# A hybrid decoder trunk: SSD decay rows spread over the partitions by DMA in place of one-hot matmuls

**Profile.** How to read it: one execution, slowest core, us unless ns; L and a number is a source line. 1 busy time by engine, 2 the same in 40 slices (tenths; PEclk the granted TensorE clock), 3 DMA queues, 4 the chain that set the end, 5 groups by cost and what they waited for, 6 DMA issues and landing times.

```text
span 1299.5 us, 24457 instructions
## 1 busy us (share of the span) xinstructions
PE 1283.9 (99%) x8540; PEld 1182.1 (91%) x8540; DVE 994.6 (77%) x1556; ACT 756.3 (58%) x1354; POOL 219.7 (17%) x276
## 2 busy tenths in 40 slices
PE   8999999999999999999999999999999999999997
PEld 7888889999999888888888888999999999888886
DVE  5888767687767888768888678999887767788754
ACT  6656554355555555545556447778865656555642
POOL 2433110122001111111111102024401201111111
PEclk9999999999999999999999999999999999999999
DMA  7666645555545656655557645444445545555760
GB/s 238 209 188 198 221 153 177 180 181 179 147 144 170 190 190 209 209 164 163 190 183 229 200 150 176 156 151 136 131 131 194 181 145 161 167 190 189 227 199 33
DMA packets 60553, 228.35 MB, mean 176 GB/s; under 512 B 6848, under 2 KB 7360, under 8 KB 60352
## 3 DMA queue, kind: packets, MB, share of 16 engines
q1 hardware_dynamic: 60048, 226.60, 54.9%
q10 hardware_dynamic: 432, 0.79, 0.2%
HBM read 226.31 MB, written 1.05 MB: 175 GB/s over the span
## 4 chain that ended last, share of the span: by engine, by line
PE 88%; DVE 7%; ACT 2%; issue 1%; DMA 1%; POOL 0%; SPq 0%; DVEq 0%; ACTq 0%; POOLq 0%
PE bank L1294 88%; DVE w_lo L748 3%; DVE acc L751 2%; ACT w_hi L374 1%; DMA raw<-w_gu 1%; DVE t L748 1%; ACT xd L374 0%; POOL ssq L1202 0%; DVE m L748 0%; DVE a L751 0%; DVE y L748 0%; PE bank L1443 0%; ACT acc L625 0%; DVE cb L748 0%; PE bank L1391 0%
## 5 line engine op out<-in xcount | busy, mean ns | idle before, releaser
L748 DVE TENSOR_TENSOR w_lo<-raw,w_hi 128x1024 fp32r<-128x1024 f32 (+2 forms) x403 | 521.1, 1296 | 37.4 <-ACT w_hi L374 35.9
L1294 PE MATMUL bank<-h,w_hi 128*128 128x512 f32 (+1 forms) x2056 | 474.7, 360 | 2.9 <-DVE w_lo L748 2.4
L374 ACT ACTIVATE w_hi<-raw 128x1024 fp32r<-128x1024 f32 (+2 forms) x403 | 442.9, 1100 | 49.3 <-PE bank L1294 46.9
L1294 PEld LDWEIGHTS bank<-h,w_hi 128*128 128x128 f32 x2056 | 354.6, 190 | 49.5 <-issue 1.7
L1294 PE MATMUL bank<-a,w_hi 128*128 128x256 f32 (+1 forms) x1856 | 383.9, 326 | 0.2 <-DVE w_lo L748 0.2
L1294 PEld LDWEIGHTS bank<-a,w_hi 128*128 128x128 f32 x1856 | 307.8, 190 | 24.9 <-DVE w_lo L748 0.4
L1294 PE MATMUL bank<-h,w_lo 128*128 128x256 f32 x1736 | 290.4, 283 | 0.0
L1294 PEld LDWEIGHTS bank<-h,w_lo 128*128 128x128 f32 x1736 | 256.4, 191 | 14.3
L1294 PE MATMUL bank<-a,w_lo 128*128 128x256 f32 x1280 | 257.3, 283 | 0.0
L374 ACT ACTIVATE corr<-bank 128x256 f32<-128x256 f32 x209 | 80.1, 384 | 261.1 <-PE bank L1294 261.1
L1294 PEld LDWEIGHTS bank<-a,w_lo 128*128 128x128 f32 x1280 | 203.2, 191 | 5.0
(11 more groups left out here) (195 smaller groups left out, 1119.7 us busy)
## 6 DMA issues: line engine op xcount, KB each, us to landing
raw<-w_gu SPq DMA_DIRECT2D x174, 512.0 KB, 3.5
raw<-w_down SPq DMA_DIRECT2D x64, 704.0 KB, 4.1
raw<-w_xbc SPq DMA_DIRECT2D x32, 512.0 KB, 3.5
raw<-w_conv_in SPq DMA_DIRECT2D x24, 512.0 KB, 4.2
raw<-w_q SPq DMA_DIRECT2D x16, 512.0 KB, 4.2
raw<-w_k SPq DMA_DIRECT2D x16, 512.0 KB, 3.5
raw<-w_v SPq DMA_DIRECT2D x16, 512.0 KB, 3.5
raw<-w_o SPq DMA_DIRECT2D x16, 512.0 KB, 3.5
```

Source lines behind the costliest of these rows:

```text
L374: return nc.scalar.activation(out, in_, ACT.Copy, scale=scale)
L748: return nc.vector.tensor_tensor(out, a, b, op)
L1294: return nc.tensor.matmul(out, lhs, rhs, start=start, stop=stop, skip_group_check=check)
```

**Timings so far.**

- time, median of 3 runs: 1301.43 us (1301.17 to 1301.54)
- the profiled execution: 1301.25 us, span 1299.5 us
- TensorE busy: 1283.9 us (99%)
- VectorE busy: 994.6 us (77%)
- ScalarE busy: 756.3 us (58%)
- chain that ended last: TensorE 88%, VectorE 7%
- moved by DMA: 228.35 MB, mean 176 GB/s
- queue of the weight loads: 54.9% of 16 engines' span
- split of a 128x1024 unit, mean: ScalarE 1.10 us, VectorE 1.30 us

**Computes.**

```python
def _segsum_exp(a_cum):
    """a_cum (..., Q) -> (..., Q, Q) with exp(a_cum[l] - a_cum[s]) for s <= l, else 0."""
    q = a_cum.shape[-1]
    diff = a_cum[..., :, None] - a_cum[..., None, :]
    mask = jnp.tril(jnp.ones((q, q), dtype=bool))
    return jnp.exp(jnp.where(mask, diff, -jnp.inf))
...
    da = (dt * a).reshape(bsz, nc, SSD_CHUNK, SSD_GROUPS, SSD_HPG)
    da = da.transpose(0, 3, 4, 1, 2)
    a_cum = jnp.cumsum(da, axis=-1)
...
    decay = _segsum_exp(a_cum)
    cb = jnp.einsum("bclgn,bcsgn->bgcls", cm, bm)
    y_diag = jnp.einsum("bgcls,bgrcls,bcsgrp->bclgrp", cb, decay, xdt)
```

**Modification.** The row copy of the cumulative decays (32 heads by 256 positions) is written in full fp32 to a scratch tensor `rows_d` in memory by ScalarE's DMA queue. SyncE, between its loads of z, waits for that store and issues eight broadcasting transfers of 2 x 512 values to all 128 partitions, straight into `decay`. VectorE adds `nacum` and takes the minimum in place. The one-hot matmuls, the three-part split of the rows, the constant `pick` and TensorE's wait ahead of the first group are gone; the differences are scheduled in steps 7 to 14 of z (two pairs of heads each), and the eight normalised inputs two a step in steps 4 to 7.

```diff
-        rows = over("rows", [P, SEQ], F32R)
+        rows = over("rows", [P, SEQ])
...
-        DECAY_BANKS = (5, 6, 4, 7)
+        SPREAD_FIRST = 9
 
         def decays_by(s):
 
-            return 0 if s < 5 else min(PAIRS, s - 4 if s < 12 else 2 * s - 15)
+            return min(PAIRS, max(0, 2 * (s - 5)))
...
+            def load_z():
+
+                for s in range(16):
+                    load(first["z"] + s, w_z[s])
+                    for g in range(GROUPS):
+                        if s == min(SPREAD_FIRST + g, 15):
+                            if g == 0:
+                                sp.wait_ge(rows_out, 16)
+                            source = rows_d[:, HPG * g:HPG * g + HPG, :].rearrange("c h i -> c (h i)")
+                            sp.dma_start(decay[:, g], source.unsqueeze(0).broadcast_to((P, 2, HPG * CHUNK))).then_inc(spread_in[g], 16)
+
...
                     if s == 4:
                         act.wait_ge(acum_ready, 2)
-                        copy(rows[:, :], bank[7][:, 0:SEQ]).then_inc(row_hi, 1)
-                        act.wait_ge(row_rest, 1)
-                        copy(rows[0:2 * H, :], acc[0][0:2 * H, :]).then_inc(row_lo, 1)
+                        copy(rows[0:H, :], bank[7][0:H, 0:SEQ]).then_inc(rows_ready, 1)
+                        act.wait_ge(rows_ready, 1)
+                        nc.scalar.dma_start(rows_d.rearrange("c h i -> h c i"),
+                                            rows[0:H, :].rearrange("h (c i) -> h c i", c=2)).then_inc(rows_out, 16)
...
-            copy(pick[:, :], cst[:, C_PICK:C_PICK + SSD_HEADS]).then_inc(consts, 1)
...
-                dve.wait_ge(row_hi, 1)
-                rest_of(acc[0][:, :], bank[7][:, 0:SEQ], rows[:, :]).then_inc(row_rest, 1)
-                dve.wait_ge(row_lo, 1)
-                rest_of(rows[H:2 * H, :], acc[0][H:2 * H, :], rows[H:2 * H, :]).then_inc(rows_ready, 1)
 
             def diffs(j):
 
                 g, r0 = j // 2, j % 2 * 2
-                dve.wait_ge(l_done, j + 1)
-                for r in range(2):
-                    hd = g * HPG + r0 + r
+                dve.wait_ge(spread_in[g], 16)
+                for r in range(r0, r0 + 2):
+                    hd = g * HPG + r
                     for c in range(2):
-                        ins = nc.vector.tensor_scalar(decay[:, g, c, (r0 + r) * P:(r0 + r) * P + P],
-                                                      bank[DECAY_BANKS[j % 4]][:, (2 * r + c) * P:(2 * r + c) * P + P],
-                                                      d["nacum"][:, c, hd:hd + 1], 0.0, ALU.add, ALU.min)
+                        part = decay[:, g, c, r * P:r * P + P]
+                        ins = nc.vector.tensor_scalar(part, part, d["nacum"][:, c, hd:hd + 1], 0.0, ALU.add, ALU.min)
                 ins.then_inc(diff_ready, 1)
...
-                    if 4 <= s < 4 + KT:
-                        k = s - 4
+                    for k in range(2 * (s - 4), 2 * (s - 3)) if 4 <= s < 8 else ():
                         stt(normed[k], x[:, k, :], gain(NORM_MIX1, k), rms[:, :]).then_inc(normed_ready, 1)
...
-            def decays(j):
-
-                g, r0 = j // 2, j % 2 * 2
-                if j == 0:
-                    pe.wait_ge(consts, 1)
-                    pe.wait_ge(rows_ready, 1)
-                if j == 2:
-                    pe.wait_ge(rms_ready, SS_INDEX[NORM_MIX1] + 1)
-                at_least(pe, diff_ready, j - 3)
-                for r in range(2):
-                    hd = g * HPG + r0 + r
-                    ins = mm(bank[DECAY_BANKS[j % 4]][:, r * SEQ:r * SEQ + SEQ], pick[:, hd:hd + 1].broadcast_to((P, P)), rows[:, :], True, True)
-                ins.then_inc(l_done, 1)
...
-                    while lcount < decays_by(s):
-                        decays(lcount)
-                        lcount += 1
...
-                        if t == 0:
-                            for j in range(lcount, PAIRS):
-                                decays(j)
...
-                        if g == 0:
-                            pe.wait_ge(diff_ready, PAIRS)
...
+    rows_d = nc.dram_tensor("rows_d", (2, SSD_HEADS, CHUNK), F32, kind="Internal").ap()
```

More of the change, by code:

```diff
@@ L63 @@
 C_TRI = C_DSKIP + SSD_HEADS
-C_PICK = C_TRI + P
-C_ALL = C_PICK + SSD_HEADS
+C_ALL = C_TRI + P
 NORM_MIX0, NORM_XA0, NORM_MIX1, NORM_XA1, NORM_FINAL, NORM_MEM = 1, 2, 5, 6, 8, 9
@@ L93, in trunk @@
 def trunk(nc, x_t, mem_t, small, w_gu, w_down, w_conv_in, w_conv_out, w_z, w_xbc, w_dt, w_ssd_out,
-          w_q, w_k, w_v, w_o, out_t):
+          w_q, w_k, w_v, w_o, out_t, rows_d):
     first, uses, n_units = plan()
@@ L152, in trunk @@
         ones = sb("ones", [P, P])
-        pick = sb("pick", [P, SSD_HEADS], F32R)
         ssq, sq = sb("ssq", [P, SEQ]), [sb(f"sq{i}", [P, SEQ]) for i in range(3)]
@@ L209, in trunk @@
         ss_done, rms_n_ready, spread_done, rms_ready = (sem(n) for n in ("ss_done", "rms_n_ready", "spread_done", "rms_ready"))
-        consts = sem("consts")
         ones_set, pads_set = sem("ones_set"), sem("pads_set")
@@ L220, in trunk @@
         acum_done, acum_ready, acum_exp, dsd_ready = sem("acum_done"), sem("acum_ready"), sem("acum_exp"), sem("dsd_ready")
-        row_hi, row_rest, row_lo, rows_ready = (sem(n) for n in ("row_hi", "row_rest", "row_lo", "rows_ready"))
-        l_done, diff_ready, decay_ready = sem("l_done"), sem("diff_ready"), sem("decay_ready")
+        rows_ready, rows_out = sem("rows_ready"), sem("rows_out")
+        spread_in = [sem(f"spread_in{g}") for g in range(GROUPS)]
+        diff_ready, decay_ready = sem("diff_ready"), sem("decay_ready")
         normed_ready, nhi_ready, nh_ready = sem("normed_ready"), sem("nhi_ready"), sem("nh_ready")
@@ L349, in _ @@
             sources = {"gu": w_gu, "down": w_down, "q": w_q, "k": w_k, "v": w_v, "o": w_o}
-            whole = {"conv_in": w_conv_in, "conv_out": w_conv_out, "z": w_z, "xbc": w_xbc, "ssd_out": w_ssd_out}
+            whole = {"conv_in": w_conv_in, "conv_out": w_conv_out, "xbc": w_xbc, "ssd_out": w_ssd_out}
             for name, units, _ in PHASES:
@@ L353, in _ @@
                     load(first["dt"], w_dt[0])
+                elif name == "z":
+                    load_z()
                 elif name in whole:
@@ L1563, in ssd @@
                 nd, nz = first["dt"], first["z"]
-                lcount = 0
                 h_now = (h_ready, H_FIRST[NORM_MIX1])
@@ L1751 @@
         _rows(t["ssd_dt_bias"][0]), _rows(t["ssd_a_log"][0]), _rows(t["ssd_d_skip"][0]),
-        upper, np.concatenate([np.tile(np.eye(SSD_HEADS, dtype=np.float32), (3, 1)), np.zeros((P - 3 * SSD_HEADS, SSD_HEADS), np.float32)])],
+        upper],
         axis=1)
@@ L1774 @@
     out = nc.dram_tensor("out_t", (P, 2, D_MODEL), F32, kind="ExternalOutput").ap()
-    trunk(nc, *args, out)
+    rows_d = nc.dram_tensor("rows_d", (2, SSD_HEADS, CHUNK), F32, kind="Internal").ap()
+    trunk(nc, *args, out, rows_d)
     got = run_bass_kernel_spmd(nc, [arrays], core_ids=[0]).results[0]["out_t"]
```

**Effect.** New time over old: 0.9978, so close to no change.

The changed kernel takes 1298.11 us (median of 11 runs, 1296.72 to 1299.27); the kernel before, beside it, 1301.16 us (11 runs, 1300.25 to 1301.54). The ratio is 0.9978, 95% interval 0.9970 to 0.9985: 3.0 us faster. The profiled execution took 1298.78 us, with a span of 1297.0 us.

The account below looks back on a forecast made before the run. The z stage was taken as bound by TensorE, busy without idle gap. From 1301.4 us, 3.7 us of removed matmuls came off and 0.2 us of stall was added: 1297.9 us, between 1297.0 and 1303.5 us.

Parts of the forecast that it names:

- The price of a matmul: TensorE in the z stage: each one-hot matmul holds it about 0.117 us, so removing 32 saves 3.7 us.
- The forecast stall: TensorE at the first xbc matmul: its load just arrives, with 0.2 us of stall allowed.
- Lighter work: VectorE in the z stage, off the path: busy too, it gets lighter work, given no price.
- The sum of the transfers: Load queue from 790 us: eight broadcasts, six z loads, first xbc load, 15 x 1.6 us, landing near 816 us.
- the rate assumed: Load queue: 512 KB costs about 1.6 us of transfer above a fixed 1.9 us, for broadcasts and loads alike.
- The strongest way to the other side: Broadcasts move at half rate, 3.2 us each; xbc load 12.8 us later, 1310.5 us; slower by over 0.2% had 0.18.

**Why the prediction was right, and which steps of it missed.**

The main cause of the 3.0 us (1301.16 to 1298.11): 32 one-hot matmuls of 128x256, worth 3.7 to 4.0 us, went from an engine that had no idle time there, and 1.6 us of that was lost again. Put back into the changed kernel with other operands and no reader, they gave 1300.69 us, beside 1300.62 of the kernel before on the same chip. Left out of the kernel before, with VectorE's work lightened and TensorE's waits for the differences taken out, they made the stretch from the dt unit to the first xbc matmul 49.2 us in place of 53.1. The three-part split of the rows had stayed in that run, so its removal has no part in the gain that shows.

**The price of a matmul held.** Four of them stood in 0.47 us, so 0.117 us each and 3.7 us for 32, by the starts and not by the recorded 0.28 us. Three runs in which TensorE had no new wait in that stretch, each by another way (broadcasts begun one load later, half of the differences left out, matmuls left out of the kernel before beside lighter differences), have it 3.96 us shorter (53.12 us against 49.15 to 49.17): 0.124 us each, 6% more than estimated. Against the changed kernel with 32 matmuls put back (52.94 us) it is 3.8 us, or 0.118 us each.

**The forecast stall was too small, and in the wrong place.** The forecast allowed 0.2 us, where the first xbc load would arrive last. In the trace of the changed kernel the stretch is 50.74 us long, so 1.6 us of the 3.96 were lost. TensorE's idle time is 0.83 us of that: twice in z, at 810.44 and 813.73 us (0.34 and 0.28 us), and 0.21 us at 819.68 in front of xbc; by the starts of the matmuls the three places cost 1.3 us, and the first matmul behind each is slower by some 0.1 us, which makes up the rest. Each time TensorE had been waiting for VectorE's split, and no load was late at these places. The late ones were those of z units 10 and 11. Unit 10 was issued at 789.39 us in place of 785.56, because SyncE stood 7.5 us at its wait for the store of the rows, and then came behind the first broadcast; unit 11, at 790.37, came behind the second. ScalarE could use them only at 796.05 and 800.94 us and stood 7.0 us for them. The sum had no term for SyncE's wait: it counted when the last load would arrive and not when each one was due. With the broadcasts begun one load later, and so also the wait for the store, and with the same bytes and work, ScalarE's waits fell to 1.4 us, TensorE had no wait, and the kernel took 1296.74 us beside 1300.62.

**VectorE got no price, and should have.** "Lighter work" was true: a difference takes 1.65 / 8 = 0.21 us out of SBUF in place, and 2.15 / 8 = 0.27 us out of PSUM before. But eight of them and a split now stood in each of eight steps, 1.65 to 2.64 us and 1.2 us beside TensorE's 2.75 us, so that VectorE, once behind, could not catch up. With half of the differences left out ScalarE still waited 7.1 us for the two loads, and TensorE for nothing. With the matmuls alone left out of the kernel before, and with the differences out of PSUM and TensorE's waits for them kept, the gain was 1.8 us; what the lighter work alone is worth is not shown, as no run changed it without those waits.

**The sum of the transfers held, though not for its reasons.** 15 x 1.6 us was to be over at 816 us. The first xbc load was issued at 806.73 us, 3.2 us later than before, and landed 8.5 us after that, at 815.2 us; ScalarE did not wait for it (the DMA issues of 806.7 to 807 us: count, KB, us to landing):

```profile
raw<-w_xbc SPq DMA_DIRECT2D x1, 512.0 KB, 8.5
```

The windows show 352 to 404 GB/s at a share of 1.03 for 15 us, where the rate assumed was about 330, and 236 GB/s in the first 5 us, where it should have been as much. With all eight broadcasts first, the first 5 us had 154 GB/s. The Trainium skill, in "DMA: Bandwidth & Descriptors", section "Queues, rings and completion order", has descriptors consumed in ring order on each DMA engine. By that a load waits behind the broadcasts ahead of it in SyncE's queue, and the run with all eight ahead of z unit 10 agrees: the load took 12.7 us to land, where 3.5 us is usual, and ScalarE, idle for 16.48 us, got it at 809.28 us.

**The strongest way to the other side did not come.** Broadcasts at half the rate would have cost 12.8 us. Rows read 128 times from the same 4 KB went at full rate once several were under way. The danger was real, in the order and not in the rate: with the same eight broadcasts all ahead of the load of z unit 10 the kernel took 1309.8 us, beside 1300.62.

**The time:** 1297.9 us was forecast, 1298.11 measured. The two misses pull against each other: the matmuls were worth 0.2 us more than priced, and the stall was 1.4 us longer. With both as measured the sum would be 1301.4 - 4.0 + 1.6 = 1299.0 us, 1.1 above the forecast. The stretch in the one profiled execution gives a gain of 2.4 us, the medians 3.0 us with an interval of 2.0 to 3.9; that the median came within 0.2 us of the forecast is luck.

**What to carry to other kernels.**

Price work taken from a saturated engine by the starts of its instructions, and then ask who else must keep up with the faster engine: the slack of a helper engine (here 6.4 us of late loads that cost nothing while the matmuls were there) shrinks by what the bound engine gains. Bulk transfers that share a queue with just-in-time loads belong behind the loads that are due next, and so does the wait for what the transfers read: an issuing engine that stands at a wait holds back every load behind it (here 3.8 us). One place in the queue was worth 1.6 us of the stretch, and the eight broadcasts in one block cost 13 us against that best order (1309.8 and 1296.74 us on one chip). When a helper's work is packed into fewer steps, compare its busy time in a step with the length of the step, not with the whole stretch.

**What the runs showed of the hardware.**

With all eight broadcasts at once, each reading 128 times from the same 4 KB in memory, the queue moved 154 GB/s in the first whole 5 us and then, with z loads queued behind, 342 and 397 GB/s at a DMA share of 0.99 and 1.04; with broadcasts and weight loads in turn it reached 404 GB/s, where the highest stretch near it before was 303. Why it begins slowly was not settled.

The in-place differences out of SBUF take 1.65 us for eight when GpSimd is idle, and 2.64 us where two of GpSimd's tensor operations fall on them. The loss is not spread: one difference under each of the two takes 0.77 us in place of 0.27, and the next one starts at 807.31 and 808.98 us, just where the two GpSimd operations end (805.83 + 1.48 and 808.13 + 0.85; timelines of GpSimd and VectorE in the changed kernel):

```profile
805.83 1.48 POOL L1264 TENSOR_TENSOR a<-gate,a 128x256 fp32r<-128x256 f32 x1 [1.55 <-ACT a L385]
806.62 0.77 DVE L1047 TENSOR_SCALAR decay<-decay,dt_nacum 128x128 f32<-128x128 f32 x1
808.13 0.85 POOL L1264 TENSOR_TENSOR a<-gate,a 128x256 fp32r<-128x256 f32 x1 [0.82 <-ACT a L385]
808.29 0.77 DVE L1047 TENSOR_SCALAR decay<-decay,dt_nacum 128x128 f32<-128x128 f32 x1
```

Out of PSUM, in the run with only the matmuls left out of the kernel before, four differences took 1.11 us in each of seven steps, with GpSimd's operations among them. The Trainium skill, in "VectorE: DVE Perf Modes", section "Mode 2×_2P — use both read ports for one tensor", has an fp32 tensor_scalar from SBUF use both read ports and one from PSUM not. The 0.21 against 0.27 us agree in direction; on instructions this short it is far from a factor of two. The Trainium skill's page "GPSIMD Engine Reference", section "Key points", says that GpSimd shares its SBUF interfaces with VectorE and that VectorE's instructions in a 2-port mode contend for them. The trace agrees: the differences out of SBUF are held up under GpSimd's operations, by 1.0 us in this row of eight, and those out of PSUM are not.

A TensorE that had stood 9.43 us came back at a granted clock of 0.50, the lower of its two levels (1.2 GHz), from 810 to 815 us, as the window of the run with all broadcasts first shows:

```profile
810.00:815.00 5.00, 3.35 (x8) 2.67 (x9) 4.63 (x12) 3.73 (x8) 2.19 (x2) 0.50 0.41 143
```
